# Scores, probabilities and values of a head in three steps of two tiles, two tiles and one, in place of five steps of one tile

## The chip, the cores and the metric

The kernel runs on one core of one Trainium2 chip. The metric is device time in microseconds. The profile is of one execution on that core: TensorE (PE, with its weight loads listed as PEld), VectorE (DVE), ScalarE (ACT), GpSimd (POOL) and SyncE (SP), each of which works through its own queue in order.

## The reference

One layer of a streaming encoder for 512 prompt tokens and 32 sample tokens, all in fp32. A normalised input goes through one projection; its columns are a pooling branch, queries and keys of two attention maps for each of 8 heads, values, and gate logits. The attention of a head is differential, and this is the part that the change touches:

```python
def diff_attend(q, k, v, mask, lam):
    s = jnp.einsum('bqhmd,bkhmd->bhmqk', q, k).astype(jnp.float32) * ATTN_SCALE
    s = jnp.where(mask, s, -jnp.inf)
    p = jax.nn.softmax(s, axis=-1)
    a = p[:, :, 0] - lam * p[:, :, 1]
    return jnp.einsum('bhqk,bkhv->bqhv', a.astype(v.dtype), v)
```

The mask lets a token see its own chunk of 64 and all before it; the sample tokens also see 128 cached keys. Each head's output is normalised, and both branches are projected, gated, merged and added to the input. A mixture of 16 experts and a last normalisation follow.

## The kernel before

Tokens lie in five tiles: 0 to 3 are the prompt's 128 rows each, and tile 4 holds the 32 sample tokens in its last rows. Every fp32 product is made of three products of high and low parts (`three`, L1643: L1645, L1646, L1647), for which ACT copies the high part (`wh<-rawA`, L679 and L779) and DVE subtracts it for the low part (`wl`, L1088 and L1203).

Every engine has its own program, written out by hand; semaphores alone tie them together, and an engine that waits holds back all that stands behind the wait in its program. PE's program for a head h projects head h and, between the products of that projection, does the attention of head h - 1. `project(h, j)` (L1769) is one of eight slices of 128 input channels: four tiles with three products of 384 columns each, then two products for the sample tile (L1786, L1787), 14 in all. A dictionary `after` names what stands behind tile t of such a slice. Heads 1 to 7 are projected so (heads 2 to 6 in a loop on each engine); the attention of head 7, the last, stands between the gate blocks 2 to 5 (`gate_block`, L1875: eight columns k of six products of 272 columns each), and what is left of head 6's attention between the gate blocks 0 and 1.

The attention of a head, in the kernel before, begins with `turn` (L1795: the transposes of q and k into PSUM banks 5, 6 and 7) and has then five steps, one for each tile t of query rows:

- PE `scores` (L1811): six products of 64 rows, three for each of the two maps, which lie on either half of the 128 rows. They go to banks 5 and 6; the tiles have 128, 256, 384, 512 and 256 keys.
- DVE (`step`, L1218): it overwrites the keys that must not be seen, takes the maxima of both maps (L1238) and makes a bias of each (`nb`, L1239).
- ACT (`step`, L800): exponentials with row sums (`E`, L828) of both maps.
- DVE: reciprocals of the sums (L1224), the ratio of the maps (L1226), and the difference of the maps (L1228).
- PE `turn_probs` (L1827): transposes into bank 7, one for each 128 keys.
- ACT copies their high parts (`ath`, L817), DVE takes the low parts (`atl`, L1244).
- PE `values` (L1835): two products for each 128 keys into bank 7.
- ACT scales the result out of bank 7 by the reciprocals (L807, L808); these outputs raise `av_ev`, for which the next `turn_probs` waits.

The steps overlap by one or two: the program of PE has values of step s - 2, scores of step s, and transposes of step s - 1 around slice s + 3. The last two steps' values and the last step's transposes stand in the next head's slices 0 and 1. Between the steps lie on ACT the evacuation of the projection out of the banks 0 to 4 (`evacuate`, L781, L792; `acc_ev`), squares of the head before (`square`, L794), and on DVE the join of the sample rows (L1249; `dec_done`), the rotation (`rope`, L1252), clamps (L1209) and the low parts of values, q and k (L1270 to L1277). Scores of step 0 wait for the low part of k (`kl`, L1274; `tr_lo`).

## Time and profile before

| | |
|---|---|
| median of 3 runs | 860.59 us (859.54 to 861.63) |
| the profiled execution's own time | 861.6 us |
| its span | 859.4 us |
| PE busy | 823.1 us, 96% |
| DVE busy | 603.4 us, 70% |
| ACT busy | 518.4 us, 60% |
| POOL busy | 86.1 us, 10% |

The attention loop lies between about 148 and 344 us of the span, the last head's attention between 359 and 395. Times of rows are counted from the span's start. In the profile a line such as L1823 is the kernel's line. Matmuls are pipelined, and their shown ends are modelled: the distance between two starts is what a product takes from PE, and a shown duration is longer. In the chain of waits, pieces go from end to end. A bracket at a row's end is how long the engine stood idle before it, and what it waited for.

### The profile page before, as it was taken

To read this page: it belongs to the slowest core of one execution; us is meant where nothing else is said; L and a number is where in the kernel's file an instruction comes from. 1 tells how busy PE (TensorE), PEld (TensorE's weight loads), DVE (VectorE), ACT (ScalarE), POOL (GpSimd) and SP (SyncE) were. 2 spreads that over 40 slices of the span, in tenths; PEclk is the share of its full clock that TensorE was granted. 3 is DMA by queue.
4 is the path that set the end of the run, shared out by engine and by line. 5 is a ranking of instruction groups with operands and counts; after the bars stand their busy time and mean duration, and the time that the engine had idled before them with its cause. 6 is when DMAs were issued, how large, how long until landed. Compare 5 with 4: busy or idle time off the path is not lost.

```text
span 859.4 us, 15963 instructions
## 1 busy us (share of the span) xinstructions
PE 823.1 (96%) x5335; PEld 749.6 (87%) x5335; DVE 603.4 (70%) x1035; ACT 518.4 (60%) x952; POOL 86.1 (10%) x75
## 2 busy tenths in 40 slices
PE   4999999999999999999999999999999999999990
PEld 4999999999999999989998888788888888888880
DVE  5363333787788778476466126799989999989994
ACT  7343313656666666555524233488888888888884
POOL 0000000000000000000000001222223322232111
PEclk9999999999999999999999999999999999999996
DMA  8622213232133213331234745799999999999824
GB/s 269 146 80 94 77 36 91 78 107 84 32 95 105 65 47 107 100 114 60 75 122 168 268 177 193 249 325 372 380 375 371 365 373 366 373 369 358 305 60 186
DMA packets 135959, 163.60 MB, mean 190 GB/s; under 512 B 18584, under 2 KB 103704, under 8 KB 135914
## 3 DMA queue, kind: packets, MB, share of 16 engines
q1 hardware_dynamic: 129818, 150.06, 52.1%
q0 software_dynamic: 5808, 12.36, 5.2%
q10 hardware_dynamic: 288, 0.59, 0.2%
q8 instruction: 28, 0.46, 0.2%
q14 instruction: 17, 0.14, 0.1%
HBM read 151.61 MB, written 20.12 MB: 200 GB/s over the span
## 4 chain that ended last, share of the span: by engine, by line
PE 89%; DVE 4%; DMA 3%; ACT 2%; issue 1%; POOLq 0%; POOL 0%; ACTq 0%; SPq 0%; DVEq 0%
PE ps L1645 25%; PE ps L1647 24%; PE ps L1646 24%; PE ps L1823 3%; PE ps L1839 2%; PE ps L2073 2%; PE ps L1786 1%; PE ps L1832 1%; PE ps L1787 1%; PE ps L1993 1%; DMA sum_rows<-yb,ydn 1%; PE ps L2000 1%; DMA gb<-in_norm_mix_g 1%; PE ps L2095 1%; PE ps L1802 1%
## 5 line engine op out<-in xcount | busy, mean ns | idle before, releaser
L1541 DVE TENSOR_TENSOR wl<-rawM,wh 128x1024 fp32r<-128x1024 f32 x189 | 224.0, 1219 | 15.7 <-ACT wh L950 14.3
L950 ACT ACTIVATE wh<-rawM 128x1024 fp32r<-128x1024 f32 x192 | 195.7, 1056 | 6.7 <-PE ps L1647 3.5
L1645 PE MATMUL ps<-hTh,wh 128*128 128x272 f32 (+2 forms) x448 | 131.6, 294 | 2.5 <-DVE wl L1088 1.9
L1647 PE MATMUL ps<-hTh,wl 128*128 128x272 f32 (+2 forms) x448 | 129.9, 290 | 0.0
L1646 PE MATMUL ps<-hTl,wh 128*128 128x272 f32 (+2 forms) x448 | 129.3, 289 | 0.0
L1645 PE MATMUL ps<-wh,xh 128*128 128x256 f32 (+1 forms) x384 | 124.6, 324 | 0.1
L1647 PE MATMUL ps<-wh,xl 128*128 128x256 f32 (+1 forms) x384 | 121.9, 317 | 0.0
L1646 PE MATMUL ps<-wl,xh 128*128 128x256 f32 (+1 forms) x384 | 121.8, 317 | 0.0
L1645 PE MATMUL ps<-wh,hTh 128*128 128x384 f32 x256 | 93.9, 367 | 0.2 <-DVE mA L1197 0.2
L1645 PEld LDWEIGHTS ps<-hTh,wh 128*128 128x128 f32 x448 | 84.7, 189 | 4.4 <-issue 2.1
L1647 PE MATMUL ps<-wh,hTl 128*128 128x384 f32 x256 | 86.5, 338 | 0.0
L1646 PE MATMUL ps<-wl,hTh 128*128 128x384 f32 x256 | 86.3, 337 | 0.0
L1646 PEld LDWEIGHTS ps<-hTl,wh 128*128 128x128 f32 x448 | 84.8, 189 | 0.0
L1647 PEld LDWEIGHTS ps<-hTh,wl 128*128 128x128 f32 x448 | 84.8, 189 | 0.0
L1645 PEld LDWEIGHTS ps<-wh,xh 128*128 128x128 f32 x384 | 72.1, 188 | 10.0 <-issue 4.0
L1088 DVE TENSOR_TENSOR wl<-rawA,wh 128x1024 fp32r<-128x1024 f32 (+2 forms) x41 | 47.6, 1168 | 43.5 <-ACT wh L679 43.2
L1646 PEld LDWEIGHTS ps<-wl,xh 128*128 128x128 f32 x384 | 72.5, 189 | 5.8
L1647 PEld LDWEIGHTS ps<-wh,xl 128*128 128x128 f32 x384 | 72.3, 188 | 5.8
L679 ACT ACTIVATE wh<-rawA 128x1024 fp32r<-128x1024 f32 (+2 forms) x41 | 41.0, 1016 | 44.2 <-PE ps L1647 34.8
L599 POOL DMA_INDIRECT sum_rows<-yb,ydn x15 | 37.7, 2512 | 193.1 <-issue 167.7
L605 POOL DMA_DIRECT2D h_rows<-hb x4 | 2.4, 602 | 530.0 <-DVE hb L1412 530.0
L1645 PEld LDWEIGHTS ps<-wh,hTh 128*128 128x128 f32 x256 | 48.1, 188 | 7.5 <-issue 4.4
(316 smaller groups left out, 1729.0 us busy)
## 6 DMA issues: line engine op xcount, KB each, us to landing
rawM<-in_w_expert_up SPq DMA_DIRECT2D x64, 512.0 KB, 9.1
rawM<-in_w_expert_down SPq DMA_DIRECT2D x64, 512.0 KB, 8.2
rawM<-in_w_expert_gate SPq DMA_DIRECT2D x64, 512.0 KB, 7.4
rawA<-in_w_in SPq DMA_DIRECT2D x64, 192.0 KB, 3.0
rawA<-in_w_in SPq DMA_DIRECT2D x20, 512.0 KB, 5.5
rawA<-in_w_attn_branch SPq DMA_DIRECT2D x8, 512.0 KB, 3.6
rawA<-in_w_out SPq DMA_DIRECT2D x8, 512.0 KB, 4.2
x<-in_x_prompt SPq DMA_DIRECT2D x4, 512.0 KB, 6.7
```

The costliest lines, as they stand in the source:

```text
L599: pool.indirect_dma_start(acc_rows[:, :], bass.IndirectOffsetOnAxis(ap=ydn[:, par:par + 1], axis=0), yb[:, par, :], None, bounds_check=TOK ...
L679: nc.scalar.activation(split_slot(n)[0][:, 0:w], rawA[:, n % RA, 0:w], ACT.Copy).then_inc(hi_done, 1)
L950: nc.scalar.activation(wh[:, (c + 1) % S, :], rawM[:, slot, :], ACT.Copy).then_inc(m_hi, 1)
L1088: V.tensor_tensor(l[:, 0:w], rawA[:, n % RA, 0:w], h[:, 0:w].bitcast(F32), ALU.subtract).then_inc(lo_done, 1)
L1541: V.tensor_tensor(wl[:, sl, :], rawM[:, slot, :], wh[:, sl, :].bitcast(F32), ALU.subtract).then_inc(m_lo, 1)
L1645: T.matmul(out, sh, mh_, start=start, stop=False, **kw)
L1646: T.matmul(out, sh, ml_, start=False, stop=False, **kw)
L1647: return T.matmul(out, sl, mh_, start=False, stop=stop, **kw)
L1786: T.matmul(ps[:, t, 0:384], both, wh[:, sl, wc], start=j == 0, stop=False)
L1823: ins = T.matmul(ps[:, 5 + m, 0:n], (ql if low_q else qh)[r, col(t)], keys, start=not (low_q or low_k), stop=low_k)
L1839: T.matmul(ps[:, 7, 0:2 * P], ath[:, kb, :], vv[:, v], start=kb == 0, stop=False)
L2073: ins = T.transpose(ps[:, 2 + k // 4, P * (k % 4):P * (k % 4 + 1)], xg[:, par, P * k:P * k + P], id_m)
```

## The change

The five tiles of a head are handled in three steps: tiles 0 and 2 together, tiles 1 and 4 together, and tile 3. The keys of the two tiles of a step stand side by side in the same PSUM banks and in the same buffer `E`, which always has 512 columns now (`PLACE`). The instructions on whole tiles stay: PE has the same products and transposes, ACT the same exponentials and outputs, DVE the same maxima and differences of maps. Reciprocals, ratios, biases, the high copy and the low part are one for a step instead of one for a tile. The three steps stand at new places between the slices and the gate blocks, on all three engines. The small tiles `mx`, `nb`, `esum`, `rinv` and `ratio` get a dimension for the tile of a step, and `E0` grows to 512 columns.

```diff
         WH = 768
+        GROUPS = ((0, 2), (1, 4), (3,))
+        NGR = len(GROUPS)
+        PLACE = {0: 384, 2: 0, 1: 0, 4: 256, 3: 0}
+        def keys_at(t):
+            return slice(PLACE[t], PLACE[t] + (P * (t + 1) if t < 4 else 2 * P))
         FINAL = (0, 4, 1, 2, 3)
...
+            def output(g, i):
+                for c, t in enumerate(GROUPS[i]):
+                    if c == 0:
+                        act.wait_ge(av_mm, NGR * g + i + 1)
+                        act.wait_ge(sq_done, NT * g + max(GROUPS[i]) + 1)
+                    scale = rinv[:, i % 2, c, 0:1]
+                    nc.scalar.activation(att[:, t, g, :], ps[:, 7, 2 * P * c:2 * P * c + P], ACT.Copy, scale=scale)
+                    ins = nc.scalar.activation(clamped[:, t, :], ps[:, 7, 2 * P * c + P:2 * P * c + 2 * P], ACT.Copy, scale=scale)
+                ins.then_inc(av_ev, 1)
+            def probs_hi(g, i):
+                act.wait_ge(ta_mm, NGR * g + i + 1)
+                nc.scalar.activation(ath[:], ps[:, 7, :].rearrange("p (k n) -> p k n", k=4), ACT.Copy).then_inc(ath_done, 1)
+            def exponentials(g, i):
+                if i == 2:
+                    act.wait_ge(ta_mm, NGR * g + 1)
+                elif not (isinstance(g, int) and g == 0):
+                    act.wait_ge(ta_mm, NGR * g)
+                for m in range(2):
+                    act.wait_ge(nb_done, 2 * NGR * g + 2 * i + m + 1)
+                    for c, t in enumerate(GROUPS[i]):
+                        ins = nc.scalar.activation(E[i % 2][:, m, keys_at(t)], ps[:, 5 + m, keys_at(t)], ACT.Exp,
+                                                   bias=nb[:, i % 2, m, c:c + 1], scale=SCALE,
+                                                   accum_out=esum[:, i % 2, c, m:m + 1])
+                ins.then_inc(exp_done, 1)
+            def attend(g, nxt, early=None, last=False):
                 act.wait_ge(acc_ev, NT * (g + 1))
                 if not (isinstance(g, int) and g == 0):
...
+                    act.wait_ge(av_mm, NGR * g)
                 act.wait_ge(ckv_in, 32 * (g + 1))
                 act.wait_ge(dec_done, g + 1)
                 nc.scalar.activation(vh[:, 0:NT, :], qkv[:, :, 2 * P:3 * P], ACT.Copy)
...
+                first = isinstance(g, int) and g == 0
+                if not first:
+                    for t in range(3):
+                        square(g - 1, t)
+                exponentials(g, 0)
+                if last:
+                    gate_block(2)
+                if not first:
+                    for t in range(3, NT):
+                        square(g - 1, t)
+                if not last:
+                    nxt(5)
+                probs_hi(g, 0)
+                exponentials(g, 1)
+                if last:
+                    nxt(5)
+                output(g, 0)
+                if last:
+                    gate_block(3)
+                if early is not None:
+                    early()
+                probs_hi(g, 1)
+                exponentials(g, 2)
+                if last:
+                    nxt(6)
+                    gate_block(4)
             def gate_block(b):
...
+            per_head = 3 + 3 * NT + 2 * NGR
             per_tail = 4
             def clamp(g, part, lk):
                 tiles = slice(0, 3) if part == 0 else slice(3, NT)
...
+                dve.wait_ge(av_ev, NGR * g + (2 if part == 0 else NGR))
                 dve.wait_ge(sq_done, NT * (g + 1))
                 lk(V.tensor_tensor(att[:, tiles, g, :], att[:, tiles, g, :], clamped[:, tiles, :], ALU.add))
                 V.tensor_scalar(clamped[:, tiles, :], att[:, tiles, g, :], CLAMP, -CLAMP, ALU.min,
                                 ALU.max).then_inc(cl_done, 1)
...
+            def probs(g, i, lk):
+                n = len(GROUPS[i])
+                dve.wait_ge(exp_done, NGR * g + i + 1)
+                lk(V.reciprocal(rinv[:, i % 2, 0:n, :], esum[:, i % 2, 0:n, :]))
+                lk(V.scalar_tensor_tensor(out=ratio[:, i % 2, 0:n], in0=esum[:, i % 2, 0:n, 0], scalar=nlam[:],
+                                          in1=rinv[:, i % 2, 0:n, 1], op0=ALU.mult, op1=ALU.mult))
+                for c, t in enumerate(GROUPS[i]):
+                    a0, a1 = E[i % 2][:, 0, keys_at(t)], E[i % 2][:, 1, keys_at(t)]
+                    ins = V.scalar_tensor_tensor(out=a0, in0=a1, scalar=ratio[:, i % 2, c:c + 1], in1=a0,
+                                                 op0=ALU.mult, op1=ALU.add)
+                ins.then_inc(am_done, 1)
+            def largest(g, i, lk):
+                dve.wait_ge(sc_mm, NGR * g + i + 1)
+                n = len(GROUPS[i])
+                for c, t in enumerate(GROUPS[i]):
+                    r = keys_at(t)
+                    ins = V.memset(ps[0:HD, 5:7, r.stop - CHUNK:r.stop] if t < 4 else ps[:, 5:7, r.start:r.start + LAST], NEG)
+                    (mark if c < n - 1 else lk)(ins)
+                for m in range(2):
+                    for c, t in enumerate(GROUPS[i]):
+                        ins = V.tensor_reduce(mx[:, i % 2, m, c:c + 1], ps[:, 5 + m, keys_at(t)], AX.X, ALU.max)
+                        (mark if c < n - 1 else lk)(ins)
+                    V.scalar_tensor_tensor(out=nb[:, i % 2, m, 0:n], in0=mx[:, i % 2, m, 0:n], scalar=-SCALE,
+                                           in1=shift[:, m:m + 1].broadcast_to([P, n]), op0=ALU.mult,
+                                           op1=ALU.add).then_inc(nb_done, 1)
+            def probs_lo(g, i):
+                dve.wait_ge(ath_done, NGR * g + i + 1)
+                V.tensor_tensor(atl[:], ps[:, 7, :].rearrange("p (k n) -> p k n", k=4), ath[:].bitcast(F32),
+                                ALU.subtract).then_inc(atl_done, 1)
             def join_sample(g):
                 dve.wait_ge(acc_ev, NT * (g + 1))
...
+                largest(g, 0, lk)
+                if not (isinstance(g, int) and g == 0):
+                    clamp(g - 1, 1, lk)
+                for i in range(1, NGR):
+                    probs(g, i - 1, lk)
+                    nxt(3 + i + (i - 1) * last)
+                    largest(g, i, lk)
+                    probs_lo(g, i - 1)
+                    if last:
+                        nxt(3 + 2 * i)
             dve.wait_ge(lam_done, 1)
...
+            def scores(g, i):
+                if i == 0:
                     pe.wait_ge(tr_lo, 2 * g + 1)
                 else:
...
+                    pe.wait_ge(tr_lo, 2 * g + 2)
+                    pe.wait_ge(exp_done, NGR * g + i)
+                for t in GROUPS[i]:
+                    for low_q, low_k in ((False, False), (True, False), (False, True)):
+                        for m, r in enumerate(HALVES):
+                            keys = (kl if low_k else kh)[r, 0:P * (t + 1)] if t < 4 else (ktl if low_k else kth)[r, :]
+                            ins = T.matmul(ps[:, 5 + m, keys_at(t)], (ql if low_q else qh)[r, col(t)], keys,
+                                           start=not (low_q or low_k), stop=low_k)
                 ins.then_inc(sc_mm, 1)
...
+            def turn_probs(g, i):
+                pe.wait_ge(am_done, NGR * g + i + 1)
+                if i:
+                    pe.wait_ge(av_ev, NGR * g + i)
+                for k in range(4):
+                    ins = T.transpose(ps[:, 7, P * k:P * k + P], E[i % 2][:, 0, P * k:P * k + P], id_m)
                 ins.then_inc(ta_mm, 1)
...
+            def values(g, i):
+                pe.wait_ge(atl_done, NGR * g + i + 1)
+                for c, t in enumerate(GROUPS[i]):
+                    vs = range(t + 1) if t < 4 else (4, NT)
+                    k0, o0 = PLACE[t] // P, 2 * P * c
+                    for kb, v in enumerate(vs):
+                        T.matmul(ps[:, 7, o0:o0 + 2 * P], ath[:, k0 + kb, :], vv[:, v], start=kb == 0, stop=False)
+                        ins = T.matmul(ps[:, 7, o0:o0 + P], atl[:, k0 + kb, :], vv[:, v, 0, :], start=False, stop=kb == len(vs) - 1)
                 ins.then_inc(av_mm, 1)
...
             project_first()
             for j in range(2, KD):
...
                 else:
-                    project(h, 0, {0: lambda: values(h - 2, 3), NT - 1: lambda: turn_probs(h - 2, 4)})
-                    project(h, 1, {3: lambda: values(h - 2, 4)})
+                    project(h, 0, {0: lambda: values(h - 2, 1), NT - 1: lambda: turn_probs(h - 2, 2)})
+                    project(h, 1, {3: lambda: values(h - 2, 2)})
                 turn(h - 1)
                 project(h, 2)
-                for s in range(NT):
-                    if s >= 2:
-                        values(h - 1, s - 2)
-                    scores(h - 1, s)
-                    project(h, s + 3, {1: lambda: turn_probs(h - 1, s - 1)} if s else {})
+                scores(h - 1, 0)
+                project(h, 3)
+                project(h, 4, {3: lambda: scores(h - 1, 1)})
+                project(h, 5, {1: lambda: turn_probs(h - 1, 0)})
+                project(h, 6, {0: lambda: values(h - 1, 0), 3: lambda: scores(h - 1, 2)})
+                project(h, 7, {1: lambda: turn_probs(h - 1, 1)})
             head(1)
             with pe.Fori(2, HEADS - 1) as h:
                 head(h)
@@ -1894,20 +1932,14 @@
                     if k in after:
                         after[k]()
-            gate_block(0, {3: lambda: values(HEADS - 2, 3), KD - 1: lambda: turn_probs(HEADS - 2, 4)})
-            gate_block(1, {5: lambda: values(HEADS - 2, 4)})
-            turn(HEADS - 1)
             last = HEADS - 1
-            def values_scores(s):
-                values(last, s - 2)
-                scores(last, s)
-            gate_block(2, {3: lambda: scores(last, 0), 7: lambda: scores(last, 1)})
-            gate_block(3, {1: lambda: turn_probs(last, 0), 3: lambda: values_scores(2),
-                           5: lambda: turn_probs(last, 1), 7: lambda: values_scores(3)})
-            gate_block(4, {1: lambda: turn_probs(last, 2), 3: lambda: values_scores(4),
-                           5: lambda: turn_probs(last, 3), 7: lambda: values(last, 3)})
-            gate_block(5, {1: lambda: turn_probs(last, 4), 4: lambda: values(last, 4)})
+            gate_block(0, {3: lambda: values(last - 1, 1), KD - 1: lambda: turn_probs(last - 1, 2)})
+            gate_block(1, {5: lambda: values(last - 1, 2)})
+            turn(last)
+            gate_block(2, {3: lambda: scores(last, 0)})
+            gate_block(3, {2: lambda: scores(last, 1), 3: lambda: turn_probs(last, 0), 7: lambda: values(last, 0)})
+            gate_block(4, {2: lambda: scores(last, 2), 4: lambda: turn_probs(last, 1), 6: lambda: values(last, 1)})
+            gate_block(5, {1: lambda: turn_probs(last, 2), 4: lambda: values(last, 2)})
             def turn_attention(t):
```

## Rows read from the trace of the kernel before

**Rows 1.** The page's chain of waits, share of the span by engine

```profile
PE 89%; DVE 4%; DMA 3%; ACT 2%; issue 1%; POOLq 0%; POOL 0%; ACTq 0%; SPq 0%; DVEq 0%
```

**Rows 2.** Busy time by stretch: a loop head and the last head

```profile
263.97:293.04 29.07, 29.07 (x192) 27.02 (x190) 23.36 (x67) 18.87 (x62) 0.00 (x0) 1.00 0.27 78
359.04:395.48 36.44, 34.66 (x272) 32.11 (x271) 24.13 (x62) 22.07 (x66) 0.00 (x0) 1.00 0.38 115
```

**Rows 3.** Chain of waits in a loop head: start, us, what

```profile
267.64 0.49 PE ps L1823 x6
268.13 0.37 PE ps L1645
270.79 0.56 PE ps L1823 x5
...
274.30 0.73 PE ps L1823 x6
```

**Rows 4.** PE's timeline in that head: start, us, line, operation

```profile
268.34 0.34 PE L1646 MATMUL ps<-wl,hTh 128*128 128x384 f32 x1
...
270.45 0.34 PE L1787 MATMUL ps<-wl,dec 128*128 128x384 f32 x1
...
284.51 0.60 PE L1832 MATMUL ps<-cst,E 128*128 128x128 f32 x4
...
285.13 0.34 PE L1646 MATMUL ps<-wl,hTh 128*128 128x384 f32 x1
...
286.90 0.28 PE L1839 MATMUL ps<-vv,ath 128*128 128x256 f32 x1
...
287.77 0.39 PE L1645 MATMUL ps<-wh,hTh 128*128 128x384 f32 x1
288.00 0.34 PE L1646 MATMUL ps<-wl,hTh 128*128 128x384 f32 x1
...
289.74 0.38 PE L1832 MATMUL ps<-cst,E 128*128 128x128 f32 x2
```

**Rows 5.** ACT's timeline in that head

```profile
281.22 0.68 ACT L828 ACTIVATE E<-ps,nb 128x512 f32<-128x512 f32 x1
...
282.55 0.32 ACT L797 ACTIVATE clamped<-clamped 128x128 f32<-128x128 f32 x1
...
285.15 0.60 ACT L817 ACTIVATE ath<-ps 128x512 fp32r<-128x512 f32 x1 [0.26 <-PE ps L1832]
285.64 0.47 ACT L828 ACTIVATE E<-ps,nb 128x256 f32<-128x256 f32 x1
...
286.54 1.64 ACT L792 ACTIVATE qkv<-ps 128x384 f32<-128x384 f32 x4
288.08 0.37 ACT L807 ACTIVATE att<-ps,rinv 128x128 f32 x1
288.35 0.36 ACT L808 ACTIVATE clamped<-ps,rinv 128x128 f32<-128x128 f32 x1
```

**Rows 6.** DVE's timeline in that head, and in the last head

```profile
266.85 0.68 DVE L1274 TENSOR_TENSOR kl<-ps,kh 128x512 fp32r<-128x512 f32 x1
...
285.78 0.69 DVE L1244 TENSOR_TENSOR atl<-ps,ath 128x512 fp32r<-128x512 f32 x1 [0.43 <-ACT ath L817]
...
290.57 0.42 DVE L1244 TENSOR_TENSOR atl<-ps,ath 128x256 fp32r<-128x256 f32 x1 [1.80 <-ACT ath L817]
...
383.23 1.23 DVE L1088 TENSOR_TENSOR wl<-rawA,wh 128x1024 fp32r<-128x1024 f32 x1 [1.32 <-ACT wh L679]
```

**Rows 7.** PE's timeline from the loop's end to the last head

```profile
345.24 0.39 PE L1645 MATMUL ps<-hTh,wh 128*128 128x272 f32 x1 [0.59 <-ACT qkv L792]
...
364.60 0.39 PE L1645 MATMUL ps<-hTh,wh 128*128 128x272 f32 x1 [0.69 <-DVE wl L1088]
...
385.63 0.65 PE L1832 MATMUL ps<-cst,E 128*128 128x128 f32 x4 [0.51 <-DVE E L1228]
```

**Rows 8.** Chain of waits at the end of attention

```profile
395.64 0.63 ACT gate L865
```

More of the change, by code:

```diff
@@ L1298, in head @@
                 lk = lambda ins: link(ins, base)
-                if first:
-                    join_sample(h - 1)
-                else:
-                    step(h - 2, NT, lk, h - 1)
+                if not first:
+                    probs(h - 2, 2, lk)
+                join_sample(h - 1)
+                if not first:
+                    probs_lo(h - 2, 2)
                 rope(h - 1, lk)
```

157 lines of the change are left out of this document (30 added, 127 removed).

## The prediction

> **What bounds the kernel now.** I read the chain of waits by engine first. PE has 89% of it, DVE 4% and ACT 2% [rows 1], so a change counts by what it does to PE's queue. Second, the busy times of one head of the attention loop and of the last head's stretch [rows 2]. A loop head takes 29.07 us with PE busy for all of it, DVE for 23.36 and ACT for 18.87. The last head, between the gate blocks, takes 36.44 us, and PE stands idle for 36.44 - 34.66 = 1.78 of it. So in the loop only work that leaves PE, or a new wait of PE, moves the time; in the last head a wait that goes is also worth something. Third, the chain and PE's timeline inside one head, for what a segment of scores costs [rows 3, 4]; then ACT's and DVE's timelines, for how late the new order makes them [rows 5, 6]; last, PE's waits in the last head and the end of attention [rows 7, 8].
>
> **PE's work.** The change removes no PE instruction: per head 30 score products, 12 transposes and 24 value products stand before and after. What goes is the number of times that PE changes between the 128-row projection products and the 64-row score products, from five to three per head. A steady projection product steps by (270.45 - 268.34) / 12 = 0.176 us for 384 columns [rows 4]. Three score pairs of 256 keys stream 3 x 256 columns, 0.35 us at that rate, and their segment takes 0.56; those of 384 keys stream 0.53 and take 0.73 [rows 3]: some 0.20 over the streaming. The first projection product behind a segment takes 0.37 in place of 0.176, another 0.195 [rows 3]. One round trip thus costs 0.395. Tile 0's short products don't reach the streaming rate (0.49 against 0.18), and about 0.12 of that stays in any order.
>
> Two round trips per head go. The bounds of each: 0.395 if the whole fixed cost belongs to the change of shape, 0.195 if every tile keeps the 0.20 inside its own segment and only the slow product behind it goes. I take 0.38, because both rows that show the excess show it at a change of shape, and a little is lost on tile 0.
>
> That a change of shape is the cause is also what the Trainium skill says (TensorEngine Tiling (Array Packing), Key Properties): changing the tiling mode drains TensorE, while going to another tile of the same mode does not. By that rule the whole 0.395 would go, 0.03 per head above my sum; by the other reading of the rows 0.37 per head less. No row of before shows two tiles behind each other, so the trace doesn't yet decide between the two.
>
> A product behind values takes 288.00 - 287.77 = 0.23 in place of 0.176 [rows 4]. Three value segments are now followed by a projection product, where two were, so 0.055 comes back. Transposes cost (285.13 - 284.51 - 0.176) / 4 = 0.11 each in any group, and four value blocks 0.87 [rows 4]: neither has a fixed part that grouping saves. Per head 2 x 0.38 - 0.055 = 0.705, over eight heads 5.6 us (bounds 2.7 and 5.9).
>
> **DVE and ACT.** DVE loses ten instructions per head (two reciprocals, two ratios, four biases, two low parts), ACT two copies. I cost that at nothing: neither engine bounds the head [rows 2]. What counts is when they are ready, now that a step carries 512 columns. I replayed the head with row durations.
>
> 1. The first two steps have room. Scores(1) come on PE 1.03 (0.49 + 0.73 less the 0.19 saved inside) + 0.2 + 26 x 0.176 = 5.8 us behind the start of scores(0). Until then DVE splits a weight slot, clears the unseen keys and takes maxima of twice 512 columns (about 0.7 each, as its other passes of 512 [rows 6]), and ACT takes the second map's exponentials (about 0.95): some 4.4, an estimate. After turn_probs of step 0, the copy and the low part take 1.27 + 0.69 = 1.96 [rows 4 to 6] against 0.45 + 11 x 0.176 - 0.17 = 2.2 until PE loads its values: 0.2 spare. The exponentials of step 1 end 0.64 + 0.49 + 4 x 0.45 = 2.9 after it, and scores(2) come after 5.0.
> 2. The head's border is tight. turn_probs of step 2 waits for av_ev, the outputs of step 1, and on ACT these stand behind the copy of step 1's probabilities, the exponentials of step 2 and four qkv evacuations. From the start of turn_probs of step 1: 0.64 to the copy (284.51 to 285.15), 0.49 to the next instruction, 1.33 for two exponentials of 512 (281.22 to 282.55), 1.54 for the evacuations (286.54 to 288.08), then four outputs, three steps of 0.27 and 0.36 [rows 4, 5]: 5.17. PE passes there after four transposes 0.45, 22 projection products 3.86, and values 0.925: 5.23 us, with its weights loaded 0.17 earlier. So it stalls by some 0.1, at six borders 0.6. The bounds are 0 and, if none of these instructions overlaps its forerunner (full durations from the same rows), 1.37 per border, 8.2 in all. I take 0.1, because the rows show the overlap on ACT everywhere. Behind the waiting transposes in PE's queue stand the whole projection and the turn.
> 3. From turn_probs of the last step to scores(0): the high copy, the low part, the rotation, a weight split, a clamp and the low parts of q and k all lie on DVE. The low part starts at 290.57 and kl ends, one head earlier, at 266.85 + 0.68 = 267.53; the next at 296.60: 6.03 later [rows 6]. Scores started 0.05 after that kl, so DVE is just in time. The step now has four blocks in place of two. That adds 0.44 to the start of the low part (1.27 after the transposes, 284.51 to 285.78, in place of 0.83, 289.74 to 290.57) and 0.26 to its length [rows 4, 6]: 0.70. PE gets 0.22 of transposes and 0.47 of values more in the same stretch: 0.69. I cost it at nothing; it would cost 0.70 a head if PE's part didn't cover it.
>
> **Leaving the loop and the last head.** gate_block(0) waits for two evacuated tiles. Before, PE stood idle 0.59 there [rows 7], some 0.75 after its queue was ready. Now the second evacuation ends 0.64 + 0.49 + 1.33 + 0.49 = 2.95 after turn_probs of step 1, and PE is ready after 0.45 + 8 x 0.176 = 1.86: about 1.2, so 0.45 is lost. (The loop hides the same wait behind values.)
>
> In the last head the old order shows idle times of 0.69 and 0.51 [rows 7], and two more make up the 1.78. As a product's shown end lies some 0.15 after PE could go on, they cost about 2.4. New: the split that ended the 0.69 is as late as ever, but scores(0) is 0.55 longer in front of it, so 0.2 stays. Values of step 1 come two gate columns after their transposes (0.45 + 12 x 0.125 = 1.95 us), while the copy and the low part of 512 need 1.27 + 0.69 and the weight load, 2.2: 0.2. turn_probs of step 2 waits for probs(2), and on DVE that stands behind the split of a gate chunk, itself behind ACT's exponentials. 0.64 + 0.49 + 1.33, ACT's half of the split 0.95, then 1.14 for DVE's half (the pair shown by the wait of 1.32 [rows 6]) and 1.2 for the three steps of probs make 5.85 against 5.4 on PE: 0.5. Together 0.9, so 1.5 is gained; bounds 0 and 2.4.
>
> The end of attention follows PE: ACT's gate copy at 395.64 and the squares behind it start when PE's last gate column is done [rows 8], so an earlier PE brings them forward.
>
> **Sum.** 5.6 - 0.6 - 0.45 + 1.5 = 6.1 us. The profiled execution took 861.6 (span 859.4 and 2.2 around it), so 855.5 for it. It lies 1.0 above the median of the three runs, 860.59; from the median 854.5.
>
> **The rivals.**
> A. Only the slow product behind a segment is saved. Then 0.185 less at each of sixteen groupings, 3.0: 857.5. For it: the 0.20 could as well belong to a tile's first weights, which the rows don't separate. Against it: within a segment the weights change too, without such a gap.
> B. The time gets longer: ACT at the head's border. Were the evacuations and outputs to start only as the instruction ahead ends, turn_probs of step 2 would wait 1.37 a head, and the sum is 6.1 + 0.6 - 8.2 = -1.5: 862.1. It decides from 1.1 us per border. For it: the border has no slack left, where before the outputs there were done 1 us early (288.35 + 0.36 against 289.74 [rows 4, 5]). Against it: ACT's starts in the rows are closer than its durations.
> C. DVE's chain to scores(0) is late by its whole 0.70 at the six borders, 4.2 less: 858.7, close to no change. For it: the 0.05 of slack. Against it: PE's stretch grows by the same 0.69.
> D. The last head gains nothing, since a new wait there takes the place of the old ones: 1.5 less, 856.0.
>
> **The numbers.** Forecast 0.55 (its own range 853 to 856.5), A 0.17, B 0.10, C 0.10, D 0.08. The range 851.8 to 860.0 holds the forecast, A, D, most of C, and the upper bounds of the savings; it leaves out B and the outer parts. About 0.2%, 1.7 us, is what a measurement of this kernel can tell from no change. Faster, below 858.9: the forecast, D, nearly all of A and half of C, less a little for what I have not seen: 0.79. Within 0.2%: 0.12, of C, the tail of A and a milder B. Slower: 0.09, of B.
>
> **What would show it.** A loop head of 28.5 us in place of 29.07; three score segments per head, with the second tile's first pair following by no more than 0.2 us; the 0.37 product three times per head. Right on the waits: PE idle about 0.1 before turn_probs of the last step, and none before scores(0). Rival A shows as a gap between the tiles of one group, B and C as PE waits on the outputs (L807 and L808 before) or on kl. The forecast is wrong if the loop head stays above 28.9.

## The result, and the profile after

The changed kernel took 852.26 us (median, 851.54 to 853.16) against 859.26 (858.45 to 861.63) of the kernel before beside it: a ratio of 0.991 [0.9897, 0.9922], 7.0 us less. The forecast was 6.1 less, 854.5. The time lies inside the wide range of 851.8 to 860.0, but 0.74 below the forecast's own range of 853 to 856.5: the base was lower than the 860.59 taken, and the saving larger than the forecast.

The first thing to do with the two traces is to cut both spans at the same events of PE, because the change touches only the attention. Each number below is the distance between two starts in PE's timeline, read from the profiled execution.

| stretch | before | after | difference | forecast |
|---|---|---|---|---|
| start to the first head's `turn` | 147.56 | 145.97 | -1.59 | 0 |
| six loop heads, `turn` to `turn` | 6 x 29.063 | 6 x 28.500 | -3.38 | -3.63 |
| `turn` of head 6 to `turn` of head 7 | 37.10 | 36.89 | -0.21 | -0.255 |
| `turn` of head 7 to the end of attention | 42.10 | 39.64 | -2.46 | -2.2 |
| attention, the three together | 253.58 | 247.53 | -6.05 | -6.1 |
| end of attention to the first gathered rows | 146.41 | 145.41 | -1.00 | 0 |
| gathered rows to the end of the span | 311.85 | 310.99 | -0.86 | 0 |

So the stage that the change touches gained what was forecast. Outside it the two profiles also differ, though no instruction there is different. Two more profiled executions of each kernel sort these differences: the first stretch had 145.91 to 146.11 in all four, so before's 147.56 was its profiled execution's own; the last one had 310.3 to 311.4 in both kernels; but the one behind the attention stayed 0.9 to 1.3 shorter in the kernel after (below).

What bounds the kernel after: its page's chain has

```profile
PE 50%; DMA 3%; issue 3%; DVE 2%; ACT 1%; POOL 0%; POOLq 0%; ACTq 0%; DVEq 0%
```

This is not a fall of PE from 89% [rows 1]: the chain shown reaches back only to 338.95 us, the end of the attention loop, so the loop is not in it. The busy times by stretch do cover it; they answer to [rows 2], columns as there:

```profile
260.14:288.62 28.48, 28.48 (x192) 26.52 (x190) 21.53 (x57) 18.27 (x59) 0.00 (x0) 1.00 0.28 79
353.86:387.85 33.99, 33.38 (x272) 31.73 (x271) 22.27 (x52) 21.27 (x64) 0.00 (x0) 1.00 0.38 123
```

A loop head still has PE busy for all of its time and the same count of 192 on PE, in 0.59 us less (0.565 in the mean of six heads); DVE's ten instructions are gone. In the last head the idle time of PE fell from 1.78 to 33.99 - 33.38 = 0.61.

PE's timeline in that loop head answers to [rows 3, 4]. Three score segments stand in it, and the second tile of a group begins at once: it starts 264.15 - 264.03 = 0.12 us behind the first tile's last pair, and that pair 0.11 behind its own forerunner.

```profile
263.44 0.34 PE L1831 MATMUL ps<-wl,dec 128*128 128x384 f32 x1
263.76 0.33 PE L1866 MATMUL ps<-kh,qh 64*128 64x128 f32 x2
263.92 0.28 PE L1866 MATMUL ps<-kh,ql 64*128 64x128 f32 x2
264.03 0.28 PE L1866 MATMUL ps<-kl,qh 64*128 64x128 f32 x2
264.15 0.39 PE L1866 MATMUL ps<-kh,qh 64*128 64x384 f32 x2
...
264.55 0.34 PE L1866 MATMUL ps<-kl,qh 64*128 64x384 f32 x2
264.82 0.45 PE L1689 MATMUL ps<-wh,hTh 128*128 128x384 f32 x1
265.10 0.34 PE L1690 MATMUL ps<-wl,hTh 128*128 128x384 f32 x1
...
279.35 0.60 PE L1875 MATMUL ps<-cst,E 128*128 128x128 f32 x4
...
284.43 0.34 PE L1831 MATMUL ps<-wl,dec 128*128 128x384 f32 x1
284.62 0.63 PE L1875 MATMUL ps<-cst,E 128*128 128x128 f32 x4
```

The border of the head is in the last three lines: from `turn_probs` of step 1 to that of step 2 PE takes 284.62 - 279.35 = 5.27 us, 0.04 more than the 5.23 of PE's own work in the forecast. ACT's timeline there answers to [rows 5]; the outputs end at 284.03 + 0.44 = 284.47, 5.12 behind 279.35, where 5.17 was forecast.

```profile
279.99 0.60 ACT L820 ACTIVATE ath<-ps 128x512 fp32r<-128x512 f32 x1 [0.26 <-PE ps L1875]
280.48 0.68 ACT L831 ACTIVATE E<-ps,nb 128x512 f32<-128x512 f32 x1
...
281.80 1.64 ACT L798 ACTIVATE qkv<-ps 128x384 f32<-128x384 f32 x4
283.28 0.42 ACT L813 ACTIVATE att<-ps,rinv 128x128 f32 x1
...
284.03 0.44 ACT L814 ACTIVATE clamped<-ps,rinv 128x128 f32<-128x128 f32 x1
```

DVE's timeline answers to [rows 6]. `kl` ends at 263.02 + 0.68 = 263.70, and the scores start at 263.76, 0.06 later: about as just in time as before. Not quite without a cost, though: in heads 1 to 6 the scores of step 0 start 0.31 to 0.33 us behind the product ahead, where in the kernel before it was 0.27 to 0.28. That is 0.04 a head.

```profile
257.43 0.69 DVE L1279 TENSOR_TENSOR atl<-ps,ath 128x512 fp32r<-128x512 f32 x1 [1.88 <-ACT ath L820]
...
263.02 0.68 DVE L1310 TENSOR_TENSOR kl<-ps,kh 128x512 fp32r<-128x512 f32 x1
```

PE's waits from the loop's end to the end of attention (total, times, longest) and the two instructions of its timeline that they stand at answer to [rows 7]:

```profile
PE ps L1689 <- ACT qkv L798: 1.0, 1, 1.0
PE ps L1956 <- DVE att L1380: 0.6, 1, 0.6
PE ps L1875 <- DVE E L1256: 0.5, 1, 0.5
```

```profile
339.38 0.40 PE L1689 MATMUL ps<-hTh,wh 128*128 128x272 f32 x1 [0.98 <-ACT qkv L798]
...
381.87 0.66 PE L1875 MATMUL ps<-cst,E 128*128 128x128 f32 x4 [0.49 <-DVE E L1256]
```

The first is the wait of gate_block(0), 0.59 before; the last is the new one of `turn_probs` of step 2 behind `probs(2)`; the one between lies behind the attention. At the end of attention the chain goes from PE's last gate column to ACT's gate copy, as in [rows 8], 7.64 us earlier on the clock of the trace (1.59 of it from the start):

```profile
387.84 0.14 PE ps L1691
387.98 0.02 issue
388.00 0.63 ACT gate L886
```

### The profile page after: what moved, and what is told of

Same layout as the page of the kernel before. It is cut to its first block, busy times and chain, and to the rows that moved or that the text cites. A ratio compares the mean times of both kernels' runs of the same rounds, so it can differ in the third digit from the quotient of the medians.

```text
span 849.9 us, 15747 instructions
## 1 busy us (share of the span) xinstructions
PE 812.9 (96%) x5335; PEld 741.8 (87%) x5335; DVE 588.4 (69%) x955; ACT 512.9 (60%) x936; POOL 85.5 (10%) x75
## 4 chain that ended last, share of the span: by engine, by line
PE 50%; DMA 3%; issue 3%; DVE 2%; ACT 1%; POOL 0%; POOLq 0%; ACTq 0%; DVEq 0%
PE ps L1689 15%; PE ps L1691 15%; PE ps L1690 15%; PE ps L2105 2%; DMA sum_rows<-yb,ydn 1%; PE ps L2127 1%; PE ps L2025 1%; DMA h_rows<-hb 1%; DMA xg<-sum_rows,idi 1%; DMA fy<-sum_rows 1%; DMA xg<-h_rows,idi 1%; PE ps L2017 0%; PE ps L2058 0%; PE ps L2059 0%; PE ps L1956 0%
## 5 line engine op out<-in xcount | busy, mean ns | idle before, releaser
L1689 PE MATMUL ps<-wh,hTh 128*128 128x384 f32 x256 | 90.0, 352 | 0.2 <-DVE mA L1226 0.2
L1689 PE MATMUL ps<-wh,hh 128*128 128x512 f32 x128 | 53.2, 415 | 0.0
```

What stands on the lines that cost most here:

```text
L1689: T.matmul(out, sh, mh_, start=start, stop=False, **kw)
```

## A difference behind the attention: filling products

Behind the attention the kernel fills a wait with 24 products of 512 columns whose results nothing reads (the line 2000 before, 2032 after): they keep PE at work until the gathered rows have come. They start 139.23 us after the end of attention in both profiles (540.37 - 401.14 and 532.73 - 393.50). PE's timeline of the kernel before there, and its busy time in that stretch (the eighth column is the granted clock):

```profile
528.31 5.71 PE L2000 MATMUL ps<-wl,wh 128*128 128x512 f32 x24
...
539.05 1.49 PE L2056 MATMUL ps<-item_hot,slot_hot 128*128 128x80 f32 x10 [1.25 <-DVE slot_hot L1489]
540.37 7.35 PE L2000 MATMUL ps<-slot_hot 128*128 128x512 f32 x24
547.55 1.03 PE L2068 MATMUL ps<-cst,xg 128*128 128x128 f32 x8
```

```profile
540.37:547.72 7.35, 7.35 (x28) 5.84 (x28) 5.56 (x19) 1.71 (x3) 2.37 (x2) 0.77 0.57 203
```

The same two of the kernel after:

```profile
531.42 1.49 PE L2088 MATMUL ps<-item_hot,slot_hot 128*128 128x80 f32 x10 [1.25 <-DVE slot_hot L1533]
532.73 5.72 PE L2032 MATMUL ps<-slot_hot 128*128 128x512 f32 x24
538.91 1.09 PE L2100 MATMUL ps<-cst,xg 128*128 128x128 f32 x8 [0.46 <-DMA xg<-h_rows,idi]
```

```profile
532.73:538.45 5.72, 5.72 (x26) 4.41 (x25) 5.30 (x19) 1.71 (x3) 2.27 (x2) 1.00 0.68 243
```

Before, the products took 7.35 us at a mean granted clock of 0.77, that is partly at the lower of the two levels, 1.2 GHz, and the rows had come before they ended. After, they took 5.72 at full clock (2.4 GHz), and PE then stood 0.46 us until the rows came. In both PE had stood idle 1.25 us a little ahead. This is worth 1.00 us between the two profiles, and the forecast has no term for it.

## The experiments

**The same two kernels again** (c_before and c_after, and one more execution of each, c_before2 and c_after2), to see how far the difference holds.

> The kernel before, unchanged, once more. Two theories for the 0.9 us by which the time fell more than the 6.1 us summed for the attention. Chance theory: the attention stage alone is shorter, by 6.1 us, and what the two profiles show elsewhere (1.6 us ahead of the attention, 0.9 us at the filling products ahead of the experts, 0.9 us at the end) comes and goes between executions of one kernel with the granted clock; then this profile, too, can show those stretches as short as the changed kernel's, and its medians lie between 858.5 and 860.5. Shift theory: the kernel before has those longer stretches each time, and this profile shows them again, with turn(0) at 147.5 us and 24 filling products that take 7.2 us.

> The changed kernel, unchanged, once more. Both theories: loop heads of 28.5 us, and turn(0) to the first transposes of the attention in 249.1 us. Chance theory: 6.1 us below the kernel before over enough runs, so a ratio of 0.993, with a low clock at the start or at the filling products in some profile. Shift theory: 7 us below again, ratio 0.9915 or less, and the start and the filling products at the full clock again.

> One more look at the kernel before, for the stretches outside the attention. If the low clock at the 24 filling products belongs to this kernel, they take 7.3 us again and the stretch from the first transposes of the attention's output to the gathered rows 146.4; if it comes and goes between executions, some look shows 5.7 and some 145 to 146.

> One more look at the changed kernel, for the same stretches. If the full clock at the filling products belongs to this kernel, they take 5.7 us again; if it comes and goes, some look shows 7.3 us and 146.4 for the stretch.

Measured: the kernel before against itself 1.0002 [0.999, 1.0014], 859.98 us; the kernel after 0.9906 [0.9891, 0.992], 850.85; the single executions 858.87 and 851.99. Attention took 253.58 and 253.54 us before, 247.50 and 247.48 after; the stretch behind it 146.41 and 146.35 against 145.07 and 145.18. The filling products took 7.34 and 7.31 against 5.72 and 5.73. So -6.05 for the attention is firm to 0.05. The first stretch went as the chance theory has it, the ratio of 0.9906 and the difference behind the attention as the shift theory has it: that difference came again in all three profiled executions of each kernel.

**Two tiles of a group apart again** (e_split): in heads 1 to 7 of the changed kernel three projection products stand between the scores of the two tiles, so that the two round trips per head come back and nothing else does.

```diff
...
-                scores(h - 1, 0)
-                project(h, 3)
-                project(h, 4, {3: lambda: scores(h - 1, 1)})
+                scores(h - 1, 0, (0,))
+                project(h, 3, {0: lambda: scores(h - 1, 0, (2,))})
+                project(h, 4, {2: lambda: scores(h - 1, 1, (1,)), 3: lambda: scores(h - 1, 1, (4,))})
```

> The changed kernel, in which the scores of the two tiles of a step no longer stand behind each other in heads 1 to 7: three projection products stand between them, so that the two changes of shape per head are back, 14 in all; the last head is left as it is. Theory of the forecast, the change of shape costs 0.38 each: 14 x 0.38 = 5.3 us more than the changed kernel, loop heads of 29.25. Rival A, only the slow product behind a segment (0.195) belongs to the change of shape, and each tile pays 0.20 in any order: 14 x 0.195 = 2.7 us more, loop heads of 28.9. A wait that the split brings would show as PE idle in front of the scores; by the replay there is none, as step 0 has 1.4 and step 1 1.9 us to spare.

Measured: 858.64 us, 0.9991 [0.998, 1.0003]; a loop head 29.260, that is 0.763 over the changed kernel, 2 x 0.38. The attention took 252.82, 5.3 more, and nearly the whole gain is gone with it. The median rose by more, 7.8; 1.3 of the rest is a lower clock at the filling products in the profile (7.33 us, and 146.39 for the stretch behind the attention). PE's timeline of this kernel at the first split:

```profile
266.53 0.34 PE L1831 MATMUL ps<-wl,dec 128*128 128x384 f32 x1
266.83 0.33 PE L1869 MATMUL ps<-kh,qh 64*128 64x128 f32 x2
...
267.11 0.28 PE L1869 MATMUL ps<-kl,qh 64*128 64x128 f32 x2
267.31 0.44 PE L1689 MATMUL ps<-wh,hTh 128*128 128x384 f32 x1
267.59 0.34 PE L1690 MATMUL ps<-wl,hTh 128*128 128x384 f32 x1
```

The excess sits at both changes of shape, and these rows show 0.31 of the 0.38: 0.30 in place of 0.176 into the segment, 0.20 in place of 0.11 out of it, and 0.28 in place of 0.176 behind the first projection product. Within a group none of the three is there (the rows of after). This settles rival A: the fixed cost belongs to the change of shape and not to a tile. What the two shapes differ in that costs the time, the rows don't show. The Trainium skill (TensorEngine Tiling (Array Packing), Key Properties) says that a change of the tiling mode drains TensorE and that going to another tile of the same mode does not; the trace agrees, in that the change of shape alone costs, 0.38 us per round trip.

**One evacuation more ahead of the border** (e_early): ACT evacuates the tiles 0 and 1 of the projection, not only tile 0, ahead of step 1's probabilities.

```diff
-                       early=lambda: evacuate(h, (0,)))
-                evacuate(h, range(1, NT))
+                       early=lambda: evacuate(h, (0, 1)))
+                evacuate(h, range(2, NT))
```

> The changed kernel, in which ACT evacuates the projection of tile 1 together with tile 0, ahead of the copy of step 1's probabilities and of the exponentials of step 2, in place of behind them. By the forecast's replay the gate stage's first block stands 1.2 us because this evacuation is late, and the head's border 0.1: both go, 1.0 + 6 x 0.07 = 1.4 us less than the changed kernel, loop heads of 28.43. Rival: the evacuation delays the copy of the probabilities behind it (it ends about when their transposes do), the values of step 1 come late, and the loop heads get longer by up to 0.3 us each, 1 to 2 us in all.

Measured: 852.32 us, 0.9911 [0.9895, 0.9927]; a loop head 28.435, 0.065 less; the stretch from head 6 to head 7 35.63, 1.26 less. So the border's stall was 0.065 a head, and the wait of gate_block(0) is gone: the waits of PE in this kernel have no line for `qkv`. The time did not follow the attention's 1.65 us: in the profile the filling products ran at the lower clock in part (7.32 us), and the stretch behind the attention took 146.39. The clocks on record point the same way: this kernel's five executions had mean granted clocks of 0.986 to 0.989, the changed kernel's twelve 0.988 to 0.992. At 0.988 the span is 849.5 here (one execution) and 850.9 and 851.2 there.

**The last step's transposes three products later** (e_late, heads 2 to 7), so that all that follows on ACT and DVE is late by 3 x 0.176 = 0.53 us. It tests whether DVE's chain to scores(0) really has no room.

```diff
-project(h, 0, {0: lambda: values(h - 2, 1), NT - 1: lambda: turn_probs(h - 2, 2)})
-                    project(h, 1, {3: lambda: values(h - 2, 2)})
+project(h, 0, {0: lambda: values(h - 2, 1)})
+                    project(h, 1, {0: lambda: turn_probs(h - 2, 2), 3: lambda: values(h - 2, 2)})
```

> The changed kernel, in which the transposes of a head's last step stand three projection products (0.53 us) later in heads 2 to 7, behind tile 0 of slice 1 instead of at the end of slice 0. Theory of the forecast (DVE's chain from these transposes through kl to the scores of step 0 is just in time, by 0.05 us): the scores and the turn come late by nearly the whole 0.53, less the 0.07 of the border's wait that goes, so loop heads of 28.9 to 29.0 and 2.7 to 3.0 us more in all. Rival (that chain has room, the coincidence at kl was chance): loop heads of 28.43 and up to 0.4 us less.

Measured: 854.53 us, 0.9943 [0.9926, 0.9959]; a loop head 28.955, 0.455 more of the 0.53. All of DVE's chain is late: in PE's timeline of one head the largest part is at the `turn`, which stands 0.41 behind the product ahead in place of 0.17 (259.81 to 259.98 in the kernel after), the scores of step 0 stand 0.43 to 0.51 behind theirs in all six heads, in place of 0.32, and in the last of these heads the wait for `kl` is named:

```profile
261.35 0.34 PE L1831 MATMUL ps<-wl,dec 128*128 128x384 f32 x1
261.76 1.09 PE L1846 MATMUL ps<-cst,qkv 128*128 128x128 f32 x8
...
323.79 0.33 PE L1866 MATMUL ps<-kh,qh 64*128 64x128 f32 x2 [0.18 <-DVE kl L1310]
```

**DVE's small operations by tile again** (e_small): reciprocals, ratios and biases one for a tile, as before the change, eight of the ten instructions.

```diff
-lk(V.reciprocal(rinv[:, i % 2, 0:n, :], esum[:, i % 2, 0:n, :]))
+for c in range(n):
+    (mark if c < n - 1 else lk)(V.reciprocal(rinv[:, i % 2, c, :], esum[:, i % 2, c, :]))
...
```

> The changed kernel with DVE's small instructions apart again: a reciprocal, a ratio and a bias for each tile in place of one for a step, eight more instructions of 0.08 to 0.2 us per head. Theory of the forecast: they lie beside PE's work, with 0.2 to 1.9 us to spare in the two steps of two tiles, so loop heads stay at 28.50 and the time at the changed kernel's. Rival: a good part of the gain came from DVE's shorter programs; then loop heads are longer by the instructions' 0.8 us or a part of it.

Measured: 851.44 us, 0.9906 [0.9889, 0.9923]; a loop head 28.518, the attention 247.61, 0.08 more than the changed kernel. DVE's fewer instructions are worth nearly nothing here.

**PE delayed by 6.1 us ahead of the attention** (e_idle): 26 products without use.

```diff
+            for _ in range(26):
+                T.matmul(ps[:, 5, :], hTh[:, 0, 0:P], hTh[:, 0, 0:512], start=True, stop=True)
```

> The changed kernel with 26 products of 512 columns, whose result nothing reads, on PE between the projection of head 0 and head 1; a filling product of this size steps by 0.2345 us, so 6.1 us, and everything behind them comes when it came before the change. Chance theory: 6.1 us more than the changed kernel. Shift theory: 7 us more, since the later stages see the old times again and lose the 0.9 us with them. A third possibility, that PE had to wait there in any case, would make it less than 6.1.

Measured: 858.32 us, 0.9986 [0.9976, 0.9996]; 7.5 over c_after, for a delay that came out at 152.27 - 145.97 = 6.3 us at the first `turn`; attention 247.51, the stretch behind it 146.92 in place of 145.07 although its filling products had the full clock (5.70): the rows came later there, and PE stood 2.01 us. So PE's time passes through to the end, and the stretch behind the attention adds its own, up to 1.9 us between the profiles: there it is the rows' arrival that ends it.

**Fewer filling products** (b_fill14 and a_fill14): 14 in place of 24, in either kernel.

```diff
-IDLE = (3, 2, 24, 6, 24, 0)
+IDLE = (3, 2, 24, 6, 14, 0)
```

> The kernel before with 14 filling products in place of 24 ahead of the gathered rows of the first expert (results that nothing reads). In the profiles of the kernel before, 3.2 us of these products ran at the low clock, and PE was done with them 5.9 us after the first had begun or later; in those of the changed kernel they ran at the full clock and PE then waited for the gather. If the low clock there is where the time beyond the attention's 6.1 us comes from, then with 14 products the gather, not the filling, sets the end in both kernels, this one is 0 to 1 us faster than the kernel before, and the difference between the two kernels shrinks to 6.1. If the filling has nothing to do with it, this kernel's time stays that of the kernel before.

> The changed kernel with 14 filling products in place of 24 at the same place. PE waited there for the gather already, so if the filling is where the two kernels differ beyond the attention: no change against the changed kernel, 851.8, and 6.1 below the same edit of the kernel before. If it isn't: also no change here, but 7 or more below the other. Should fewer filling products let the clock fall at the first expert, both lose about a microsecond.

Measured: 858.53 us, 0.9986 [0.9974, 0.9997], from before; 852.71, 0.9906 [0.9889, 0.9923], from after: with neither at the low clock in these products (3.43 and 3.45 us for the 14) the two kernels stand 5.82 us apart, near the 6.02 of their attention. The interval of the second ratio is 1.5 us wide to either side, so this alone does not show that the filling made the difference. In this pair the stretches behind the attention are 146.13 and 145.77. Fewer products are no gain to the kernel after. PE's timeline of a_fill14:

```profile
532.69 3.45 PE L2032 MATMUL ps<-slot_hot 128*128 128x512 f32 x14
539.25 1.97 PE L2100 MATMUL ps<-cst,xg 128*128 128x128 f32 x8 [3.11 <-DMA xg<-h_rows,idi]
540.87 2.40 PE L2167 MATMUL ps<-item_w,slot_hot 128*128 128x160 f32 x10
```

Behind an idle time of 3.11 us the transposes take 1.97 in place of 1.09, and the products after them 2.40 in place of 1.33 (a_fill14 against c_after). The granted clock is 0.50 over these transposes and 1.00 in c_after, so the lower clock comes where the work is.

**Is the clock at the filling products the change's, or the moment's?** One, two and four products without use ahead of the attention, in either kernel, shift all that follows by 0.23, 0.47 and 0.94 us. The edit is that of e_idle with another count.

> The changed kernel with one idle product of 512 columns (0.23 us) ahead of the attention. If the low clock at the 24 filling products ahead of the first expert belongs to the kernel before, they take 5.7 us here at full clock, and the gathered rows are turned 145.1 to 145.4 after the attention. If it belongs to the moment at which they begin, one of the three shifts gives 7.3 us and 146.4.

> The changed kernel with two idle products of 512 columns (0.47 us) ahead of the attention. Clock of the filling products bound to the kernel: 5.7 us for the 24, as with one. Bound to the moment: 7.3 us in one or two of the shifts by 0.23, 0.47 and 0.94 us.

> The changed kernel with four idle products of 512 columns (0.94 us) ahead of the attention. Clock of the filling products bound to the kernel: 5.7 us for the 24. Bound to the moment: 7.3 us in one or two of the shifts by 0.23, 0.47 and 0.94 us.

> The kernel before with one idle product of 512 columns (0.23 us) ahead of the attention. Clock of the filling products bound to the kernel: 7.3 us for the 24, as in the kernel before. Bound to the moment: 5.7 us in one or two of the shifts by 0.23, 0.47 and 0.94 us.

> The kernel before with two idle products of 512 columns (0.47 us) ahead of the attention. The changed kernel with one idle product had the filling products at 7.03 us, so the clock is not the change's alone. Bound to the moment: 5.7 us and 145.1 to 145.4 in this shift or the next; if it stays at 7.1 to 7.3, the kernel before meets the low clock more often than the one after.

> The kernel before with four idle products of 512 columns (0.94 us) ahead of the attention. Bound to the moment: 5.7 us and 145.1 to 145.4 in this shift or in that by two; if both stay at 7.1 to 7.3, the kernel before meets the low clock more often than the one after.

| | 24 filling products | stretch behind the attention | attention | time, one run |
|---|---|---|---|---|
| after + 1 | 7.03 | 146.43 | 247.53 | 854.04 |
| after + 2 | 5.70 | 145.16 | 247.60 | 852.68 |
| after + 4 | 5.75 | 145.45 | 247.53 | 854.45 |
| before + 1 | 7.09 | 146.40 | 253.55 | 863.19 |
| before + 2 | 7.11 | 146.40 | 253.58 | 861.89 |
| before + 4 | 5.69 | 145.91 | 253.57 | 860.52 |

Each line is one profiled execution. Both kernels have both clocks. The stretches of a_plus1, then of b_plus4 (the granted clock is the eighth column):

```profile
533.40:540.43 7.03, 7.03 (x27) 5.64 (x28) 5.32 (x16) 1.69 (x3) 2.47 (x2) 0.81 0.60 210
```

```profile
539.65:545.34 5.69, 5.68 (x26) 4.40 (x25) 5.27 (x19) 1.71 (x3) 2.33 (x2) 1.00 0.69 244
```

So the clock there is not the work of the three steps alone: the lower one came to the changed kernel with one product more, and the full one to the kernel before with four. That the shift decides is not shown, as each was profiled once. The time from the span's start does not: before + 2 begins these products at 539.57 at the lower clock and before + 4 at 539.65 at full clock, after + 1 at 533.40 at the lower and after + 2 at 533.34 at full. Chance between executions stays a rival; three profiles alike for each unshifted kernel speak against it and do not rule it out. The price is not fixed either: at the lower clock the stretch behind the attention took 146.35 to 146.43 in all nine such profiles, at full clock 145.07 to 145.91, and 146.92 in e_idle, mostly as the rows came.

**A version that is faster than both** (e_best): e_early, and in the last head ACT's outputs of step 1 ahead of the gate block's work, and DVE's split of the last gate chunk behind `probs` of step 2.

```diff
                 if last:
+                    output(g, 1)
                     nxt(6)
                     gate_block(4)
...
-            output(HEADS - 1, 1)
...
-                    if last:
-                        nxt(3 + 2 * i)
+                    if last and i == 1:
+                        nxt(5)
...
             probs(HEADS - 1, 2, link)
+            split_to(GB0 + 7)
```

> The same earlier evacuation, and in the last head ACT's outputs of step 1 ahead of the last gate split and of gate block 4, and DVE's last gate split behind the probabilities of step 2. By the replay the transposes of the last step stand 0.5 us behind that split: 0.5 less than with the earlier evacuation alone, so 1.9 us below the changed kernel and some 9 below the kernel before. Rival: the split, now later, makes gate block 6 wait, and the 0.5 comes back there.

Measured: 849.63 us, 0.988 [0.9864, 0.9896]; 849.39 to 850.92 in four executions; attention 245.16, that is 2.37 less than the changed kernel (loop heads 0.07 each, head 6 to head 7 1.24, the last head 0.71). Of PE's three waits in the kernel after only the one behind the attention is left:

```profile
PE ps L1957 <- DVE att L1381: 0.6, 1, 0.6
```

## Why the prediction was right about the attention, and the step that failed

- **PE's work.** Forecast 0.705 a head. With the border's stall away (e_early) a loop head is 29.063 - 28.435 = 0.63 shorter, 0.08 less than the term; 0.04 of that are the later scores of step 0, the rest has no shown place. The 0.38 per round trip itself is what e_split measures. Rival A, 0.195 per trip, is out.
- **The border on ACT.** Forecast 0.1 a head, measured 0.065. Rival B, 1.37, is out: ACT's instructions overlap there as the rows of before showed.
- **DVE's chain to scores(0).** Costed at nothing, with no room: 0.06 us of slack in the trace, 0.04 a head paid, and e_late pays 0.455 of 0.53. Rival C did not come, because PE's stretch grew by nearly the same amount as DVE's, as the forecast had it.
- **DVE's ten instructions less**, costed at nothing: e_small confirms it for eight of them, 0.08 us over the whole attention.
- **Leaving the loop.** Forecast a loss of 0.45; the wait shown grew from 0.59 to 0.98, by 0.39. The forecast's own terms, 2.95 and 1.86, make a wait of 1.1 and not 1.2, so a loss of 0.35. e_early takes the wait away and gains 1.26 there.
- **The last head.** Forecast 1.5 from waits beside PE's 0.705; measured 2.46 in all, so 0.25 more. The three waits forecast at 0.2, 0.2 and 0.5 are there, at about 0.2, 0.2 and 0.7: the transposes start 381.87 - 381.08 = 0.79 behind the product ahead, in place of 0.125. The 0.5 came from a slip, since its terms add up to 5.75 and not 5.85, which leaves 0.35. Rival D is out.
- **The sum over the attention** came to 6.05 against 6.1. The mechanism was right, but that the total is so close is partly luck: the loop gave 0.25 less than forecast, and the last head 0.25 more.
- **The step that failed is the last one, the sum against the whole time**: "from the median 854.5" took the 6.1 off 860.59, the median of three runs, and put everything outside the attention at nothing. The measured time is 2.24 lower. The larger part is the base: with three executions more the median of the kernel before was 859.26, 1.33 lower (859.33 over 29 others). From 859.26 the same 6.1 would have given 853.2. The smaller part is a saving of 7.0 in place of 6.05. Of these 0.95, 0.3 lie outside the span: the forecast kept the kernel before's 2.2 us around the span for the changed kernel too, but time less span is 2.13 to 2.33 in all 66 executions of the kernel before on record with their spans, and 1.76 to 1.98 in all 12 of the changed kernel. 859.26 - 6.05 - 0.3 = 852.9; the median was 852.26, and the 0.65 left has no shown place.
- **The clock, a term put at nothing.** The filling products ended 1.0 us earlier in the profile after, which would fill that gap. On the profile before they take 7.35 us for 24, where 24 products of the same size just ahead, at 528.31, take 5.71, so a clock below full could have been read there, and with it the chance that this stretch changes. But the record of the timed executions says that this is not the main part. Each has its mean granted clock beside its span, and at equal clock the spans of the two kernels still stand 6.5 to 6.9 apart, 0.4 to 0.9 more than the attention (few executions of the kernel after, so these are rough):

| mean granted clock | before: mean span (executions) | after: mean span (executions) | difference |
|---|---|---|---|
| 0.988 | 857.5 (24) | 851.05 (2) | 6.5 |
| 0.990 | 857.0 (10) | 850.3 (5) | 6.7 |
| 0.991 | 856.9 (10) | 850.0 (2) | 6.9 |
| 0.992 | 855.9 (5) | 849.2 (3) | 6.7 |

What stays open: where these 0.4 to 0.9 us of the span lie, and why 0.3 less lie outside it. The mean clock says how much of an execution ran at the lower level, not where, and only the profiled executions show the stretches. One profile is one execution, so a profile and a median need not fit: e_small, whose filling products took 7.22 us, is as fast as the kernel after, and so is a_fill14, whose last stretch took 313.85 in place of 311. What decides the clock at the filling products was not found.

## What to carry to other kernels

Where products over 128 rows and over 64 rows take turns in PE's queue, count the changes and not the products: each round trip here cost 0.38 us, and grouping saved it as long as ACT and DVE could still deliver larger steps in time, which a replay of their queues from row durations foretold to 0.2 us. Look for the engine whose instructions are just in time: what is left of the gain lies in reordering ahead of them, as one evacuation moved took another 1.65 us out of the attention here. And before you take a forecast off a median, ask how firm the median is (three runs were 1.3 us off here), and don't put the rest of the program at nothing: look for stretches at less than full clock in the profile before, where two profiles can differ by a microsecond, and compare executions of equal mean clock.

## What the runs showed of the hardware

The granted clock differed between executions with the same work. At the start, the first 24 us had a mean of 0.93 in the profile before and 1.00 in that after; the first head's `turn` came at 147.56 and 145.97. It is not the change's: of the twenty profiles four had 0.93 there, of before, b_plus1, a_plus4 and e_best. The row of before, then that of after:

```profile
0.00:24.00 24.00, 12.51 (x70) 11.79 (x71) 15.36 (x25) 16.68 (x27) 0.20 (x4) 0.93 0.81 243
```

```profile
0.00:24.00 24.00, 11.59 (x84) 10.94 (x85) 15.42 (x25) 16.58 (x27) 0.20 (x4) 1.00 0.80 243
```

At the 24 filling products it was 0.77 to 0.81 in nine profiles and 1.00 in nine, behind the same 1.25 us of idle time, and alike in the three profiles of either unshifted kernel. With 14 of them the idle time of 3.11 us that followed was paid by work at the lower clock behind it (1.97 and 2.40 us in place of 1.09 and 1.33); the medians show no loss by it, 852.71 against 852.26 and 858.53 against 859.49.
